# Moving the root of a first RMS norm from the activations to behind the first products

## What was changed

The raw residual is transposed as soon as it lands; `hh` and `hl` hold the residual times the gain, without the root. The reciprocal roots are put in behind the products: as a row (spread over the partitions by two small products into bank 7, and copied by VectorE) for hf, hq and the rope tables, and as a column in ScalarE's evacuations of hi, rv, rgate and hgate. For hi's second half the column is picked out in reverse order. The weights of unit 0 come in quarters and those of unit 1 in halves, each with its own semaphore. Unit 2 joins the units whose low weights are multiplied last, and the products of ones go from 11 to 4. ScalarE's sigmoid and silu of hf and hq read what VectorE scaled, and its cast of the weight three units ahead comes behind them.

```diff
-LOW_LAST = (1, at("aq"))
+LOW_LAST = (1, 2, at("aq"))
...
+        def pieces_landed(u):
+            return (S["raw_q0"], S["raw_q1"], S["raw_q2"], raw_sem[0]) if u == 0 else (S["raw_h0"], raw_sem[1])
...
 # TensorE
             def x_turn_first():
                 for t in range(TT):
-                    eng.wait_ge(S["x_w"], t + 1)
+                    eng.wait_ge((S["d_x0"], S["d_x1"])[t], 16)
                     for k in range(KT):
-                        m = eng.transpose(x_bank(k)[:, t * P:(t + 1) * P], work_t[:, t, k * P:(k + 1) * P], ident[:, :])
+                        m = eng.transpose(x_bank(k)[:, t * P:(t + 1) * P], x[:, t, k * P:(k + 1) * P], ident[:, :])
...
+            def root_spread():
+                eng.wait_ge(S["x_rs0"], 2)
+                for t in range(TT):
+                    m = mm(PS[7][:, tokens(t)], rs[:, t:t + 1].broadcast_to([P, P]), ident[:, :], True, True)
+                m.then_inc(S["x_bc0"], 1)
...
-            idle_products(8)
+            idle_products(4)
...
-            idle_products(3)
             x_turn_first()
...
 # VectorE
             def prenorm_first():
...
+                eng.wait_ge(S["colsT"], 1)
+                tensor(col1[:, :], PS[2][:, 0:ROWS1]).then_inc(S["cols"], 1)
+                eng.wait_ge(S["cols"], 1)
+                for n in range(4):
+                    split_piece(n)
+                    eng.wait_ge(S["hh"], 2 * n + 2)
+                    for k in (2 * n, 2 * n + 1):
                         stt(hl[:, k, :], x_bank(k), gain(0, k), hh[:, k, :].bitcast(F32), ALU.mult,
                             ALU.subtract).then_inc(S["hl"], 1)
+                x_root(0, 0).then_inc(S["x_rs0"], 1)
+
+            def h_scaled(u):
+                role, i = UNITS[u][4:]
+                wait_used(eng, u)
+                tt(g_qk[:, 2 * i:2 * i + 2, 1 if role == "hf" else 0, :], bank(u)[:, :].rearrange("p (h t) -> p h t", h=2),
+                   x_row0.unsqueeze(1).broadcast_to([P, 2, SEQ]), ALU.mult).then_inc(S["h_scaled"], 1)
+
+            def first_root_row():
+                x_root(0, 1).then_inc(S["x_rs0"], 1)
+                eng.wait_ge(S["x_bc0"], 1)
+                link(tensor(x_row0, PS[7][:, 0:SEQ]))
...
+                    link(tt(turns, turns, both(x_row0), ALU.mult))
...
+                if u in (0, 1, 3):
+                    h_scaled((1, 2, None, 3)[u])
                 for s in splits_at(u)[u in GROUP_AT:]:
...
+                if u == -2:
+                    first_root_row()
+                    h_scaled(0)
+                if u == -1:
+                    root_back()
...
 # ScalarE
             def prenorm_first():
...
+                eng.wait_ge(S["d_x0"], 16)
+                x_root(0, 0)
                 eng.wait_ge(S["cols"], 1)
...
+                for n in range(4):
+                    high_piece(0, n)
+                    eng.wait_ge(S["x_t"], n + 1)
+                    for k in (2 * n, 2 * n + 1):
+                        act(hh[:, k, :], x_bank(k), ACT.Copy, scale=col1[:, R_NORM + k:R_NORM + k + 1]).then_inc(S["hh"], 1)
+                high_piece(1, 0)
+                high_piece(1, 1)
+                eng.wait_ge(S["d_x1"], 16)
+                x_root(0, 1)
...
-                    if s in SPLIT_OF and s >= 2 and u not in (0, at("hq")):
+                    if s in SPLIT_OF and s >= 2 and role not in ("hf", "hq"):
                         high(s)
...
+                if u == at("hi", 1):
+                    t_evac(u, 0)
...
+                if role in ("hf", "hq"):
+                    eng.wait_ge(S["h_scaled"], u + 1)
                 if role == "hf":
-                    act(g_qk[:, 2 * i:2 * i + 2, 1, :], pair, ACT.Sigmoid).then_inc(S["evac_act"], 1)
-                    if i == 0:
-                        high(AHEAD)
+                    f = g_qk[:, 2 * i:2 * i + 2, 1, :]
+                    act(f, f, ACT.Sigmoid).then_inc(S["evac_act"], 1)
+                    high(u + AHEAD)
                 elif role == "hq":
-                    act(g_qk[:, 2 * i:2 * i + 2, 0, :], pair, ACT.Silu).then_inc(S["evac_act"], 1)
-                    if i == 0:
-                        high(u + AHEAD)
+                    q = g_qk[:, 2 * i:2 * i + 2, 0, :]
+                    act(q, q, ACT.Silu).then_inc(S["evac_act"], 1)
+                    high(u + AHEAD)
```

More of the change, by code:

```diff
@@ L338, in build @@
         names = (
-            "raw0 raw1 raw2 raw3 raw_half hi hi_half lo_half lo_dve used evac_act evac_dve "
+            "raw0 raw1 raw2 raw3 raw_q0 raw_q1 raw_q2 raw_h0 hi hi_piece hi_half lo_piece lo_dve used evac_act evac_dve "
             "up_half up_low up_sum x_row x_hsq x_hb d_x0 d_x1 d_rows d_small d_tables d_causal d_wg d_u d_bias d_out d_grow d_gate piece fin_c "
-            "const d_masks masks cols colsT step_dve lo_ada mod x_ssq x_sd x_rs den_fold den_sum x_own x_w x_n x_t ada_sum h_back hh hl hpart wk hturn "
+            "const d_masks masks cols colsT step_dve lo_ada mod x_ssq x_sd x_rs den_fold den_sum x_own x_w x_n x_t ada_sum h_back hh hl hpart h_scaled x_rs0 x_bc0 wk hturn "
             "ysq yb ysd yh yl_pool yl_dve yl6 acc mturn "
@@ L464, in build @@
         row_part = view(10496, SEQ)
+        x_row0, back_pick = view(4096, SEQ), view(4352, P)
         def x_rms(n):
@@ L588, in wait_home, with piece_of @@
                 wait_used(eng, u - RING)
+        def pieces_landed(u):
+            return (S["raw_q0"], S["raw_q1"], S["raw_q2"], raw_sem[0]) if u == 0 else (S["raw_h0"], raw_sem[1])
+        def piece_of(u, n):
+            w = KT // len(pieces_landed(u))
+            return slice(w * n, w * n + w)
         def bank(u):
@@ L673, in _ @@
                     wait_low(eng, u - RING)
[L674 to L677, removed]
+                if u < 2:
+                    for n, landed in enumerate(pieces_landed(u)):
+                        c = piece_of(u, n)
+                        eng.dma_start(slot(raw, u)[:, c, :], unit_src(u)[:, c, :]).then_inc(landed, 16)
                 else:
@@ L699, in both @@
                     return m
-                for half in range(2):
-                    if half == 0:
-                        eng.wait_ge(S["hi_half"], 1)
+                for n in range(4):
+                    if n < 3:
+                        eng.wait_ge(S["hi_piece"], n + 1)
                     else:
                         eng.wait_ge(S["hi"], SPLIT_OF[u] + 1)
-                    for k in range(4 * half, 4 * half + 4):
+                    for k in range(2 * n, 2 * n + 2):
                         eng.wait_ge(S["hh"], k + 1)
                         both(slot(wh, u), hh, k, first=k == 0)
-                    if half == 0:
-                        eng.wait_ge(S["lo_half"], 1)
+                    if n < 3:
+                        eng.wait_ge(S["lo_piece"], n + 1)
                     else:
                         wait_low(eng, u)
-                    for k in range(4 * half, 4 * half + 4):
+                    for k in range(2 * n, 2 * n + 2):
                         both(slot(wl, u), hh, k)
-                    for k in range(4 * half, 4 * half + 4):
+                    for k in range(2 * n, 2 * n + 2):
                         eng.wait_ge(S["hl"], k + 1)
@@ L800, in f_low_last @@
                 wait_bank(eng, u, BANK_OF[u])
[L801 to L805, removed]
+                for n in range(2):
+                    if (u, n) == (1, 0):
+                        eng.wait_ge(S["hi_half"], 1)
+                    else:
+                        eng.wait_ge(S["hi"], SPLIT_OF[u] + 1)
+                    for g in range(2):
+                        for k in range(4 * n, 4 * n + 4):
+                            c, dst = slice(g * P, (g + 1) * P), o[:, g * SEQ:(g + 1) * SEQ]
+                            mm(dst, w_hi[:, k, c], hh[:, k, :], (g, k) == (0, 0), False)
+                            mm(dst, w_hi[:, k, c], hl[:, k, :], False, False)
+                if u == 1:
+                    root_spread()
                 wait_low(eng, u)
@@ L935, in x_turn @@
                         else:
-                            eng.wait_ge(S["x_w"], TT + 2 * t + k // 4 + 1)
+                            eng.wait_ge(S["x_w"], 2 * t + k // 4 + 1)
                     src = x if n in LATE else work_t
@@ L1118, in _ @@
                     continue
-                if kind != "C" and u != 0:
+                if kind != "C" and u > 1:
                     eng.wait_ge(S["hi"], SPLIT_OF[u] + 1)
@@ L1261, in x_root, with split_piece @@
                 return eng.reciprocal(rs[:, t:t + 1], sd[:, t:t + 1])
[L1263 to L1267, removed]
+            def split_piece(n):
+                c = slice(n * UELEMS // 4, (n + 1) * UELEMS // 4)
+                eng.wait_ge(pieces_landed(0)[n], 16)
+                if n < 3:
+                    eng.wait_ge(S["hi_piece"], n + 1)
+                else:
+                    eng.wait_ge(S["hi"], 1)
@@ L1268, in split_half @@
```

(31 more changed lines are left out.)

## The program it belongs to

```python
def rmsnorm(x, g):
    y = x * lax.rsqrt(jnp.mean(x * x, axis=-1, keepdims=True) + EPS)
    return y * g

h = rmsnorm(x, g[0])
p = h @ w_in
hq, hf, hi, hgate, rq, rk, rv, rgate = jnp.split(p, splits, axis=-1)
f = lb + (1.0 - lb) * jax.nn.sigmoid(hf)
o_hg = hgrn2_scan(silu(hq), 1.0 - f, jnp.log(f), hi)       # decays by chunk
o_hg = head_rmsnorm(o_hg, hg_norm_g) * silu(hgate)
o_ret = retention_scan(rope(rq), rope(rk) * RET_DK ** -0.5, rv)
o_ret = head_rmsnorm(o_ret, ret_norm_g) * silu(rgate)
y = concatenate([o_hg, o_ret]) @ w_out
```

## Where the time went without the edit

| what | before |
|---|---|
| median of 3 runs | 958.46 us (958.42 to 958.7) |
| the profiled execution's own time | 957.97 us |
| its span | 956.2 us |
| TensorE busy (PE) | 947.7 us, 99% |
| VectorE busy (DVE) | 702.5 us, 73% |
| ScalarE busy (ACT) | 541.2 us, 57% |
| PE busy from 0 to 1 us | 0.09 us |
| PE busy from 1 to 10.6 us | 9.56 us, products of ones and transposes |
| PE busy from 36 to 48 us | 11.69 us |
| PE busy from 120 to 940 us | 818.68 us of 820 |
| granted TensorE clock from 0 to 940 us | 1.00 |

### Profiler output for the unedited kernel

The page is one execution under the profiler, slowest core; times in us unless marked ns, Lnnn a source line. Parts: engine busy times, 40 slices in busy tenths (PEclk is TensorE's granted clock), DMA queues, the critical chain, the costliest instruction groups (busy, mean ns, idle before and its releaser), DMA issues.

```text
span 956.2 us, 12826 instructions
## 1 busy us (share of the span) xinstructions
PE 947.7 (99%) x5052; PEld 817.6 (86%) x5052; DVE 702.5 (73%) x953; ACT 541.2 (57%) x733; POOL 52.7 (6%) x31
## 2 busy tenths in 40 slices
PE   9999999999999999999999999999999999999997
PEld 8898888888888889978888888888888888888886
DVE  6989556687888868996687888869546888755464
ACT  7855563765544557665765544558445557535433
POOL 0000000000000001030000000000000000003000
PEclk9999999999999999999999999999999999999999
DMA  9954436367767764434567767874665444466511
GB/s 333 310 177 137 172 133 195 136 223 258 245 225 244 253 211 166 143 133 143 188 225 262 240 225 243 289 209 129 232 209 181 149 161 146 168 215 235 205 45 45
DMA packets 122863, 187.26 MB, mean 196 GB/s; under 512 B 5331, under 2 KB 88756, under 8 KB 122804
## 3 DMA queue, kind: packets, MB, share of 16 engines
q1 hardware_dynamic: 122368, 186.05, 58.8%
q10 hardware_dynamic: 436, 0.40, 0.1%
HBM read 185.37 MB, written 1.06 MB: 195 GB/s over the span
## 4 chain that ended last, share of the span: by engine, by line
PE 91%; DVE 3%; ACT 1%; issue 1%; ACTq 0%
PE bank L692 89%; DVE wl L1223 1%; DVE arena L1229 1%; PE bank L938 1%; PE bank L1023 0%; ACT arena L1869 0%; ACT wh L1874 0%; DVE arena L1226 0%; DVE arena L1223 0%; PE bank L1102 0%; ACT L1869 0%; PE bank L890 0%; PE bank L752 0%; DVE scr L1223 0%; DVE decay L1223 0%
## 5 line engine op out<-in xcount | busy, mean ns | idle before, releaser
L1223 DVE TENSOR_TENSOR wl<-raw,wh 128x2048 fp32r<-128x2048 f32 (+1 forms) x157 | 359.7, 2294 | 129.9 <-ACT wh L1874 102.5
L1874 ACT CAST wh<-raw 128x2048 fp32r<-128x2048 f32 x155 | 294.8, 1912 | 126.3 <-PE bank L692 124.8
L692 PE MATMUL bank<-hx,wh 128*128 128x512 f32 (+1 forms) x1280 | 294.9, 362 | 0.4 <-ACT arena L2068 0.3
L692 PEld LDWEIGHTS bank<-hx,wh 128*128 128x128 f32 x1280 | 220.5, 190 | 31.7 <-issue 1.2
L692 PE MATMUL bank<-wh,hx 128*128 128x512 f32 x560 | 179.6, 394 | 0.8 <-ACT hx L1869 0.5
L692 PE MATMUL bank<-hx,wl 128*128 128x256 f32 x1088 | 174.3, 282 | 0.0
L692 PEld LDWEIGHTS bank<-hx,wl 128*128 128x128 f32 x1088 | 156.7, 190 | 8.8
L692 PE MATMUL bank<-wh,yh 128*128 128x512 f32 (+1 forms) x420 | 163.4, 389 | 0.0
L692 PE MATMUL bank<-wl,yh 128*128 128x512 f32 (+1 forms) x420 | 162.8, 388 | 0.0
L692 PE MATMUL bank<-wh,yl 128*128 128x512 f32 (+1 forms) x420 | 162.6, 387 | 0.0
L692 PEld LDWEIGHTS bank<-wh,hx 128*128 128x128 f32 x560 | 104.8, 188 | 23.3 <-issue 1.6
(11 more groups left out here) (202 smaller groups left out, 724.1 us busy)
## 6 DMA issues: line engine op xcount, KB each, us to landing
raw<-in_mlp_w SPq DMA_DIRECT2D x64, 1024.0 KB, 5.3
raw<-in_w_in SPq DMA_DIRECT2D x40, 1024.0 KB, 5.0
raw<-in_ev_w_in SPq DMA_DIRECT2D x19, 1024.0 KB, 5.3
raw<-in_w_ada SPq DMA_DIRECT2D x12, 1024.0 KB, 5.1
raw<-in_od_w_in SPq DMA_DIRECT2D x12, 1024.0 KB, 5.2
raw<-in_ev_w_out SPq DMA_DIRECT2D x6, 1024.0 KB, 4.9
raw<-in_od_w_out SPq DMA_DIRECT2D x4, 1024.0 KB, 4.9
raw<-in_w_o_conv SPq DMA_DIRECT2D x4, 1024.0 KB, 4.9
```

Source lines behind the costliest of these rows:

```text
L692: return eng.matmul(o, l, r, start=start, stop=stop, skip_group_check=True)
L1223: return eng.tensor_tensor(o, x, y, op)
L1874: eng.copy(part(wh, u), part(raw, u)).then_inc(S["hi"], 1)
```

## Expected

TensorE, busy for 99% of the span, was taken as the bound. An early-start gain shrinking from 2.4 to 1.2 us, then a serial chain starting the h_back products 2.5 us later than before, gave 960.7 us, range 957.4 to 962.0.

## Timing with the edit

Change in run time: +0.5%.

The changed kernel takes 963.17 us (median of 4 runs, 962.83 to 964.24) against 958.44 us: 4.73 us more, a ratio of 1.005 with a 95% interval from 1.0038 to 1.0062. The profiled execution took 963.05 us, its span is 961.1 us. TensorE is busy for 946.2 us of it, VectorE for 704.9 and ScalarE for 542.4: the work of each engine has hardly changed, TensorE waits more.

A forecast was written before the change was run, and what follows sets the result against it.

The forecast's parts named there:

- the price of the gap: TensorE at unit 4's h_back products: they start 2.5 us later than before, and nothing behind them gives it back.
- The chain: VectorE and ScalarE from unit 2's end near 27.1 us: work in series frees the bank at about 40.2, wanted at 36.5.
- The start: TensorE's first product: some 2.4 us earlier, at about 8.2 us, limited by the second residual half and first weights.
- The first bank: Unit 2 reusing unit 0's bank: the first sigmoid ends at about 21.3 us, so the gain shrinks to 1.2 us.
- The sum: Whole kernel: 960.7 us forecast, with the h_back products starting 2.5 us later than before.
- The other side: VectorE and ScalarE have 3.7 us more room than the chain allows: 1.2 us stay, 957.3 us; chance of faster 0.12.

## Looking back

### Why the prediction was right in direction and too small in size

**Main cause.** The forecast was 960.7 us, with 962.0 as its upper end; the kernel took 963.17. The change puts VectorE's scaling between the products of unit 3 (the second of hq's weights) and the silu that frees their PSUM bank, and it puts that scaling behind the split of weight 5, which waits for a cast. The products with `h_back` (the second half of hi's tokens, in unit 4) take the same bank: they start at 41.30 us instead of 37.70, after TensorE has stood idle for 3.00 us, and behind that gap its clock falls. With that one scaling moved ahead of the split, and all else of the change kept, the kernel took 958.66 us, against 958.58 for the kernel before on the same chip.

**The step that failed: the price of the gap.** The forecast said that the h_back products start later and nothing behind them gives it back. It took the products behind the gap at their old speed, without a reason. The twelve products of unit 4 behind the gap took 4.44 us instead of 2.72, at a granted clock of 0.50 for most of them, after 3.00 us without a product: 1.72 us more. With products of ones put into the gap the clock stayed at 1.00 and the twelve took 2.86 us; that kernel's time, 962.56 us, fell by too little to show it as well, so this price rests on the rows. It is the largest term that the sum lacked.

**The chain: right in kind, 1.1 us too short.** The forecast added scaling, split, gates, logarithm, table load, silu, cast, split, scaling and silu to 40.2 us for the bank (its terms give 40.3) and a start of the h_back products 2.5 us later than before. They started 3.60 us later. Of the 1.1 us, 0.8 are unit 2's later end (27.9 instead of 27.1 us, most of it by the first sigmoid, see below); from there to the h_back products the chain took 13.4 us where the forecast had 13.1. A further wait of 0.73 us ahead of unit 4, for the silu of unit 2 in the other bank, was overlooked, but the gap behind it hid it. With TensorE waiting for the scalings alone instead of the sigmoids and silus, this wait and the one for the first sigmoid went and the kernel took 962.05 us.

**The start: right.** The forecast let the first product start at about 8.2 us, 2.4 us earlier, held by the second residual half and the first weights. It started at 8.33, 2.29 us earlier, in the profiled run. Other profiled runs with the same start show 8.41 to 10.25 us, which the forecast did not have.

**The first bank: right in kind, 0.6 us short.** The forecast let the first sigmoid, which frees the bank for unit 2, end at 21.3 us and the gain shrink to 1.2 us. It ended at 21.84, unit 2 started at 21.95, and 0.57 us of the gain were left. The forecast timed this sigmoid by ScalarE's own work, its table loads and a root, and put its wait for VectorE at nothing: the sigmoid's table load began at 19.92, after 0.74 us idle, behind VectorE's scaling of unit 0 that ended at 19.85. That scaling needs the row of roots, whose two spreading products TensorE starts only at 18.05 us, behind the first products of unit 1. The Trainium skill, page "ScalarE: Activation LUTs", section "Step-by-step: what each stage is for", says that the compiler places a table load right before the activation that needs it; this trace agrees: the activation begins 0.01 us behind the load. Here the wait stood ahead of both.

**The sum.** 3.60 us at the h_back products and 1.72 us for the clock, less 0.55 us behind unit 5 (the first scores to unit 6 took 0.81 us instead of 1.36; 0.31 of that had been a wait for ScalarE's evacuation of hi, which is gone), are 4.77 us, and the median moved by 4.73. The forecast's 960.7 us are 2.3 us more than before, where its own sum gives 2.5, or 961.0 us. To these 2.5 the 1.1 and the 1.7 have to be added, and the 0.55, which it did not have either, taken off.

**The other side.** The forecast's rival, 957.3 us if the engines had more room, did not come about. Even with the scaling moved, and so without the main loss, the change won nothing (958.66 against 958.58 us). In that run's profile the wait for the sigmoid's bank took 1.38 us, the one for the silu's 0.73 and the two products that spread the roots 0.36 (20.02 to 20.38), together 2.47. An early start wins 2.29 us, as in the changed kernel's profile. That the two cancel in the median is an estimate from two profiles: the one with the scaling moved began 1.92 us later (10.25 against 8.33 us) and took 960.64 us, so an equal start would give 958.7.

### What to carry to other kernels

Work that is moved behind the products lands between a product and the release of its PSUM bank, so its cost is read from the order of the engine that does it: what stands ahead of it there, and what that waits for. Before moving an operation behind the products, follow the bank's release through each engine's program order; then put the releasing operation ahead of one that would stand there waiting for something else. Look also on which side of a wait a table load falls: in the changed kernel the first sigmoid's load at 19.92 us stood behind its wait for VectorE, while the load at 26.84 us ran ahead of one (its activation began at 32.17, after 4.05 us idle). A gap on TensorE should be priced with the products behind it, not by its length alone: behind 3.00 us of gap they cost 1.72 us more.

### What the runs showed of the hardware that was not expected

A gap of 3.00 us between products was followed by the lower clock, and it came only after TensorE had begun again: the granted clock was still 1.00 in the gap, and 0.50 between 42.2 and 45.3 us. Two more kernels show it: with the cast of weight 6 ahead of the last silu the gap was 3.00 us, and with the banks taken back behind the scaling 3.28 us, and the next twelve products took 4.45 and 4.44 us. With gaps of 1.38 and 0.73 us alone, as in the run with the scaling moved, it stayed at 1.00.

With 4 products of ones instead of 11 the start varies from profile to profile. Two rows make the difference. Ahead of the transposes TensorE waits for the transfer of `in_rows`, 0.68 to 2.03 us in the five profiles with the changed start; the transposes began at 5.62 to 6.98 us. And the sixteen transposes took 1.91 us in the changed kernel's profile, and 3.62 us in this row of the run with the gap filled, with the same program up to there:

```profile
5.72 3.62 PE L967 MATMUL bank<-ident,x 128*128 128x128 f32 x16
```

They took 3.62 us in three of the five profiled runs with the changed start, although the records give a granted clock of 1.00 there. The changed kernel's runs spread over 1.4 us and those with the scaling moved over 2.5 us, against 0.6 us for the kernel before in the 14 runs beside the experiments. Whether the missing products of ones make the transposes slow was not tried.
